# Token layout turned by the host, fp32 products for the convolution tiles, and half of the w_ada sums on TensorE

### Which function is being tuned?

```python
mod_lat = silu(c) @ w_ada + b_ada              # six rows of 1024: sh1, sc1, gt1, sh2, sc2, gt2
mod_ctx = silu(c_ctx) @ w_ada + b_ada
h_lat = rms_norm(x_lat, g_pre_mix) * (1 + sc1) + sh1
h_ctx = rms_norm(x_ctx, g_pre_mix) * (1 + csc1) + csh1
# token_mixer: gate and value columns of w_in -> a * sigmoid(gate) -> depthwise conv, width 31
#              -> LayerNorm -> swish; q, k, v columns -> windowed attention, also over 256 context keys
y = concat([conv, attention]) @ w_out
x = x + gt1 * rms_norm(y, g_post_mix)
h = rms_norm(x, g_pre_ffn) * (1 + sc2) + sh2
# peer_ffn: queries, two top-16 searches a head, 128 experts a token:
f = sum over picks of (softmax weight * gelu(h . u_emb[idx])) * v_emb[idx]
out = x + gt2 * rms_norm(f, g_post_ffn)
```

### What does the change do?

- The host hands the tokens over turned (`xt`: two halves of 416 tokens, channels on the partitions) and rolled so that the core's 158 convolution tokens come first. The turns on TensorE go. The mean squares are sums over partitions by TensorE products with ones; the reciprocal root is then a row of 416 values on each partition, and VectorE multiplies each of 8 channel blocks of each half by it.
- The tokens are modulated and split in three groups: the 158 convolution tokens, the other 258 of the first half, and the second half.
- The 8 convolution tiles are fp32 products, with no split of weights and no wait for split tokens. They load into six buffers.
- The last third of w_ada (`sum_last`, 8 blocks) is summed on TensorE between the k and v pieces. The middle third is still summed on VectorE, all eight blocks before the first score; its blocks load after those of the last third, through the same four buffers.
- The gate rows are made on all four pairs before y is read; those of the last third come from one partition each.

```diff
-            first = groups[0][1] // P
+            for i in range(4):
+                load_tokens(i)
             for k in range(KD):
                 sp.dma_start(ada_first[k], io["w_ada"][k * P:(k + 1) * P, 0:2 * D]).then_inc(ada_first_in[k], 16)
...
             def load_mod(m):
-                half, k = divmod(m, KD)
+                k = m % KD
                 if m < ADAS:
                     sp.wait_ge(ada_mm, m + 1)
+                elif m < KD + ADAS:
+                    sp.wait_ge(last_mm, m - ADAS + 1)
                 else:
-                    sp.wait_ge(macc_done, m - ADAS + 1)
-                c0 = (2 + 2 * half) * D
+                    sp.wait_ge(macc_done, m - ADAS - KD + 1)
+                c0 = (4 if m < KD else 2) * D
...
-            for m in range(ADAS, EARLY + ADAS):
+            for m in range(ADAS, 2 * KD):
                 load_mod(m)
...
-            for m in range(EARLY + ADAS, NADA):
-                load_mod(m)
...
+            def project_conv(tile_range):
+                for i in tile_range:
+                    wait_tile(pe, i)
+                    if last_in_bank(i) is not None:
+                        wait_read(pe, last_in_bank(i))
+                for k in range(KD):
+                    if 0 in tile_range:
+                        pe.wait_ge(modulated, k + 1)
+                    for i in tile_range:
+                        last = nc.tensor.matmul(bank(bank_of[i])[:, 0:SPAN], raw_of(i)[:, k * P:(k + 1) * P],
+                                                x_t[0][:, k, 0:SPAN], start=(k == 0), stop=(k == KD - 1))
+                        if k == KD - 1:
+                            last.then_inc(piece_mm, 1)
...
+            def sum_last(k):
+                out = bank(SUM_BANK)
+                if k == 0:
+                    pe.wait_ge(brow_in, 16)
+                    for j in range(4):
+                        nc.tensor.matmul(out[32 * j:32 * j + 32, :], ident[:, 0:32],
+                                         macc[:, 2 + j // 2, (j % 2) * HALF:(j % 2 + 1) * HALF], start=True, stop=False)
+                pe.wait_ge(ada_in[k % ADAS], 16 * (k // ADAS + 1))
+                for j in range(4):
+                    last = nc.tensor.matmul(out[32 * j:32 * j + 32, :], silu_c[:, k, :],
+                                            ada[:, k % ADAS, j * HALF:(j + 1) * HALF], start=False, stop=(k == KD - 1))
+                last.then_inc(last_mm, 1)
...
+        SUM_AFTER = {9: 0, 11: 1, 13: 2, 15: 3}
+        SUM_AFTER_V = {0: 4, 1: 5, 2: 6, 3: 7}
...
             for t in range(CA):
                 project_v(t)
+                sum_last(SUM_AFTER_V[t])
                 i = tiles.index(("q", t))
                 wait_split(pe, i)
                 project(number[("q", t, OWN0)], 1, i, OWN)
-                if t == 1:
+                if t == 2:
                     pe.wait_ge(conv_done, CC)
                     mean_of(conv, 0, mean_mm)
...
             def normalise_tokens(g):
-                t0, t1 = groups[g][0] // P, -(-sum(groups[g]) // P)
...
-                c.then_wait(v, nc.vector.reciprocal(rstd[:, t0:t1], std[:, t0:t1]))
-                for t in range(t0, t1):
-                    r = KEY_ROWS[t]
-                    nc.vector.tensor_scalar(x_sb[0:r, t, :], x_sb[0:r, t, :], rstd[0:r, t:t + 1], None,
-                                            ALU.mult).then_inc(xn_done, 1)
+                c.then_wait(v, nc.vector.reciprocal(rstd_rows[g], rstd_rows[g]))
+                for k in range(KD):
+                    nc.vector.tensor_tensor(x_t[g][:, k, :], x_t[g][:, k, :], rstd_rows[g], ALU.mult).then_inc(xn_done, 1)
+
+            def square_later():
+                for k in range(KD):
+                    v.wait_ge(x_in[4 + k // 2], 16)
+                    nc.vector.tensor_tensor(later_sq[:, k, :], x_t[1][:, k, :], x_t[1][:, k, :],
+                                            ALU.mult).then_inc(later_squared, 1)
...
             for n in range(KD):
                 split(n)
-            split_weights(1)
-            split_weights(2)
+            gated(0)
+            square_later()
+            gated(1)
+            for n in range(KD, 2 * KD):
+                split(n)
+                if n == KD + 4:
+                    gated(2)
+            split_weights(NCONV)
+            gated(3)
+            split_weights(NCONV + 1)
             normalise_tokens(1)
-            for n in range(NCONV):
-                if n >= 1:
-                    split_weights(n + RING - 1)
-                if n % 2 == 1:
-                    gated(n // 2)
-                for m in TURNS_AFTER.get(n, ()):
-                    split(m)
+            split_weights(NCONV + 2)
+            for n in range(2 * KD, 3 * KD):
+                split(n)
...
-            for m in range(MODS_BEFORE_CENTRED, EARLY):
+            for m in range(MODS_BEFORE_CENTRED, KD):
                 add_mod(m)
             v.wait_ge(cstd_done, 1)
...
                 if g < PAIRS:
                     normalise(2 * g + 1)
-                if g >= 2:
-                    add_mod(EARLY + g - 2)
-            add_mod(EARLY + PAIRS - 1)
-            for m in range(2):
+                if g == PAIRS - 1:
+                    for m in range(3):
+                        gate_row(m)
+            for m in range(3, MODB):
                 gate_row(m)
-            for m in range(EARLY + PAIRS, NADA):
-                add_mod(m)
...
-        own["xs"] = np.concatenate([x[rows].reshape(LAT, D), a["ctx"][0]])
+        latents = np.roll(x[rows].reshape(LAT, D), PAD - GRID_W, axis=0)
+        keys = np.concatenate([latents, a["ctx"][0]])
+        own["xt"] = keys.T.reshape(KD, P, 2, FIRST).transpose(2, 1, 0, 3)
+        own["x_own"] = latents[OWN0:OWN0 + OWN]
```

More of the change, by code:

```diff
@@ L177, in build @@
         RING = 3
+        part_at = wide.at
         w_part = wide.take(RING, 2, D, dt=BF16)
+        wide.at = part_at
+        w_more = wide.take(RING, D)
         wide.again()
@@ L182, in build @@
         wq_first = wide.take(2, D)
-        slab = region("slab_reg", TT * D)
-        x_sb = slab.take(TT, D)
+        BIAS_A = 5
+        slab = region("slab_reg", max(KD * KEYS, KD * D_NA + BIAS_A * LAT))
+        x_t = [slab.take(KD, FIRST) for _ in range(2)]
         slab.again()
         wv_part = slab.take(KD, 2, D_NA, dt=BF16)
-        BIAS_A = 5
         bias_a = slab.take(BIAS_A, LAT)
@@ L195, in build @@
         k_sb = qkv.take(CA, KEYS)
+        v_at = qkv.at
         v_sb = qkv.take(TT, D_NA)
+        qkv.at = v_at
+        later_sq = qkv.take(KD, FIRST)
+        qkv.at = v_at + TT * D_NA
         q = qkv.take(CA, OWN)
@@ L220, in build @@
         att = conv_reg.take(CA, OWN)
+        last_rows = conv_sq.rearrange("p c n -> p (c n)")
+        rstd_rows = [a.rearrange("p c n -> p (c n)")[:, 0:FIRST] for a in (conv_sq, conv_out)]
         conv_std = sb("conv_std", OWN)
@@ L300, in build @@
         ones_set = sem("ones_set")
-        x_in = [sem(f"x_in{t}") for t in range(TT)]
+        x_in = [sem(f"x_in{i}") for i in range(KD)]
         ada_in = [sem(f"ada_in{i}") for i in range(ADAS)]
@@ L312, in build @@
         mod1_done = sem("mod1_done")
-        tr_mm = sem("tr_mm")
         modulated = sem("modulated")
         h_hi = sem("h_hi")
+        h_hi_act = sem("h_hi_act")
         h_lo = sem("h_lo")
-        w_in = [sem(f"w_in{i}") for i in range(RAWS)]
+        w_in = [sem(f"w_in{i}") for i in range(RAWS + RING)]
         w_hi = sem("w_hi")
@@ L385, in build, with tokens @@
         dve = sem("dve")
-        groups = [(0, 3 * P), (3 * P, KEYS - 3 * P)]
-        turns = [(g, k) for g in range(2) for k in range(KD)]
+        groups = [(0, 0, SPAN), (0, SPAN, FIRST), (1, 0, KEYS - FIRST)]
+        turns = [(g, k) for g in range(3) for k in range(KD)]
+        HI_ON_ACT = [2 * KD + k for k in range(1, KD, 2)]
+        def tokens(n):
+            g, k = turns[n]
+            which, a, b = groups[g]
+            return x_t[which][:, k, a:b]
         tiles = [(kind, c) for c in range(CC) for kind in ("gate", "value")]
@@ L425, in wait_split, with slot_of, before_in_slot, wait_tile @@
         def wait_split(engine, i):
-            engine.wait_ge(w_lo, i + 1)
+            engine.wait_ge(w_lo, i - NCONV + 1)
+        def slot_of(i):
+            return i % (RAWS + RING) if i < NCONV else i % RAWS
+        def before_in_slot(i):
+            return max((j for j in range(i) if slot_of(j) == slot_of(i)), default=None)
+        def wait_tile(engine, i):
+            engine.wait_ge(w_in[slot_of(i)], 16 * sum(slot_of(j) == slot_of(i) for j in range(i + 1)))
         def raw_of(i):
-            raw = w_raw[:, i % RAWS]
+            raw = w_raw[:, slot_of(i)] if slot_of(i) < RAWS else w_more[:, slot_of(i) - RAWS]
             return raw.rearrange("p (k n) -> p k n", k=2) if tiles[i][0] == "v" else raw
@@ L489, in _ @@
                 load_tile(i)
-            for t in range(first, TT):
-                load_tokens(t)
+            for i in range(4, KD):
```

(62 more changed lines are left out.)

152 lines of the change are left out of this document (80 added, 72 removed).

### What did one profiled run look like?

How to read it: one execution, slowest core, us unless ns; L and a number is a source line. 1 busy time by engine, 2 the same in 40 slices (tenths; PEclk the granted TensorE clock), 3 DMA queues, 4 the chain that set the end, 5 groups by cost and what they waited for, 6 DMA issues and landing times.

```text
span 636.4 us, 5902 instructions; the slowest of 8 cores (630.1 to 636.4 us)
## 1 busy us (share of the span) xinstructions
PE 469.4 (74%) x1844; PEld 233.1 (37%) x1844; DVE 373.4 (59%) x991; ACT 168.7 (27%) x397; POOL 125.4 (20%) x139
## 2 busy tenths in 40 slices
PE   2468899997997567686777688588767756767655
PEld 0038655654554543242333334234322222222222
DVE  0059899986887865555545655555555553444342
ACT  1168442225413211311311311221221131111112
POOL 2000000000000332323323232323232232222200
PEclk9997999999999978889889898979898898898987
DMA  8994978496969899999999999999999999999980
GB/s 235 340 309 118 313 265 267 145 299 229 343 213 316 289 315 336 339 341 342 326 331 342 342 338 344 330 332 339 341 346 343 328 334 324 334 346 340 342 306 34
DMA packets 30433, 192.46 MB, mean 302 GB/s; under 512 B 3329, under 2 KB 3585, under 8 KB 9793
## 3 DMA queue, kind: packets, MB, share of 16 engines
q0 software_dynamic: 18432, 134.23, 62.2%
q1 hardware_dynamic: 11970, 57.86, 27.8%
HBM read 191.55 MB, written 0.52 MB: 302 GB/s over the span
## 4 chain that ended last, share of the span: by engine, by line
DMA 57%; DVE 17%; PE 15%; issue 6%; ACT 2%; SPq 2%; POOL 0%; DVEq 0%
DMA ada_reg<-in_peer_uv,idx 24%; DMA wide_reg<-in_peer_uv,idx 19%; PE ps L776 9%; DMA macc<-in_peer_uv,idx 7%; DMA wide_reg<-in_w_in_t 5%; DVE conv_reg L1124 5%; DVE macc L1110 4%; PE ps L576 2%; DMA ada_reg<-in_w_ada 2%; DVE wide_reg L1051 2%; DVE wide_reg L1073 1%; PE ps L663 1%; SPq L468 1%; SPq L476 1%; DVE slab_reg L1051 1%
## 5 line engine op out<-in xcount | busy, mean ns | idle before, releaser
L1424 DVE CUSTOM_DVE_ANT_0 wide_reg<-wide_reg,ps 128x1024 f32<-128x1024 f32 x63 | 76.9, 1221 | 95.6 <-DMA wide_reg<-in_peer_uv,idx 95.6
L1027 POOL DMA_INDIRECT ada_reg<-in_peer_uv,idx x52 | 49.0, 943 | 323.1 <-DVE idx L1364 211.5
L1424 DVE CUSTOM_DVE_ANT_0 wide_reg<-ada_reg,ps 128x1024 f32<-128x1024 f32 x52 | 63.5, 1221 | 74.4 <-DMA ada_reg<-in_peer_uv,idx 74.4
L776 PE MATMUL ps<-wide_reg 128*128 128x512 f32 x132 | 66.3, 645 | 27.4 <-ACT wide_reg L972 27.4
L776 PE MATMUL ps<-ada_reg,conv_reg 128*128 128x512 f32 x112 | 64.0, 727 | 27.8 <-ACT conv_reg L972 27.8
L1027 POOL DMA_INDIRECT wide_reg<-in_peer_uv,idx x63 | 59.3, 942 | 113.2 <-PE ps L776 111.9
L776 PE MATMUL ps<-wide_reg,conv_reg 128*128 128x512 f32 x120 | 61.5, 658 | 17.8 <-ACT conv_reg L972 17.8
L776 PE MATMUL ps<-ada_reg,wide_reg 128*128 128x512 f32 x96 | 49.4, 662 | 21.1 <-ACT wide_reg L972 21.1
L576 PE MATMUL ps<-wide_reg 128*128 128x158 bf16 (+2 forms) x480 | 56.8, 281 | 5.8 <-DVE wide_reg L1073 4.2
L776 PEld LDWEIGHTS ps<-wide_reg 128*128 128x128 f32 x132 | 26.7, 210 | 67.8 <-ACT wide_reg L972 37.3
L978 ACT ACTIVATE conv_reg<-conv_reg 128x2 f32<-128x2 f32 x64 | 13.0, 203 | 143.5 <-DVE conv_reg L1424 143.5
(11 more groups left out here) (186 smaller groups left out, 547.1 us busy)
## 6 DMA issues: line engine op xcount, KB each, us to landing
ada_reg<-in_w_ada SPq DMA_DIRECT2D x20, 1024.0 KB, 8.8
wide_reg<-in_w_in_t SPq DMA_DIRECT2D x20, 512.0 KB, 6.8
wide_reg<-in_w_out SPq DMA_DIRECT2D x4, 1024.0 KB, 14.3
qkv_reg<-in_wq_t SPq DMA_DIRECT2D x4, 1024.0 KB, 26.4
slab_reg<-in_xs SPq DMA_DIRECT2D x6, 512.0 KB, 22.4
qkv_reg<-in_w_ada SPq DMA_DIRECT2D x3, 1024.0 KB, 22.0
slab_reg<-in_wq_t SPq DMA_DIRECT2D x3, 1024.0 KB, 16.9
slab_reg<-in_bias SPq DMA_DIRECT2D x5, 288.0 KB, 8.2
```

Source lines behind the costliest of these rows:

```text
L776: last = nc.tensor.matmul(bank(F_BANKS + h), diag[n % DIAGS], uv_buf[n % PAIR_BUFS][:, D + h * HALF:D + (h + 1) * HALF], start=(n == 0), s ...
L1027: pool.indirect_dma_start(uv_buf[n % PAIR_BUFS], None, io["peer_uv"], bass.IndirectOffsetOnAxis(ap=idx[:, n:n + 1], axis=0)).then_inc(uv_i ...
L1424: nc.vector.tensor_tensor_reduce(prod, uv_buf[n % PAIR_BUFS][:, 0:D], banks(Y_BANKS), 1.0, 0.0, ALU.mult, ALU.add, dots[:, n:n + 1]).then_ ...
```

### What were the times without the change?

| what | value |
|---|---|
| time, median of 3 runs | 638.99 us |
| the profiled execution's own time | 638.19 us |
| its span on the slowest core (core 3) | 636.4 us |
| spans of the eight cores | 630.1 to 636.4 us |
| granted clock, mean of the cores | 0.920 to 0.940 |
| PE, DVE, ACT, POOL busy | 469.4, 373.4, 168.7, 125.4 us |
| chain that ended last | DMA 57%, DVE 17%, PE 15%, issue 6% |
| gathers' queue | 134.23 MB, 62.2% of 16 engines' span |

### What happened to the run time?

Slower: a run takes 4.9% more time than it did.

With the change the kernel takes 670.79 us (median of 4 runs; 639.5 us before on the same chip). It is slower: the ratio to the kernel before is 1.0491, with a 95% interval of 1.0467 to 1.0514. One of the four runs of each kernel was a slow one, some 17 to 20 us above its others, and is left out of the ratio. The time lies 31 us above the kernel before, all of it ahead of the gathers.

What follows compares the result with a forecast made beforehand. VectorE, w_ada loads and TensorE were to take turns bounding the first 216 us, with the DMA-filled gathers behind unchanged. Plus 7 us ahead of the first score and minus 11 behind gave 4 us less: 635 us, range 628 to 642.

Steps and rivals of the forecast that it cites:

- The delay ahead of the first score: Ahead of the first attention score: the wait of 9.9 us for w_ada blocks gets longer, plus 7 us.
- The gain behind it: Among and behind the heads: seven `add_mod` of 2.35 us go, five in the chain, minus 11.8 us; about 1 us returns.
- The first tap: VectorE ahead of the taps: loses 8.5 us of low parts, gains new token work; taps start within 2 us of before.
- TensorE's eighth sum: Last third of w_ada on TensorE: the eighth sum, needed by the middle third's fourth block, comes at about 131 us.
- VectorE's last one: Middle third's sums on VectorE: five blocks and one product after the eighth sum end near 151 us, against 144.1 before.
- The last q piece: TensorE ahead of the first score: the last q piece, at 131.86 us before, hardly moves.
- TensorE pays about 8 us for the eight sums: TensorE's sums of the last third of w_ada: about 8 us, from 24 such products that kept it busy 5.59 us.
- The forecast's strongest rival: Heads to y: their own chain starts 8 us later, gives back only three sums, 641 us; chance of slower 0.22.
- all of this new work at some 3 us: VectorE ahead of the taps: eight squarings, full-width products with the root and a reciprocal of 416 columns, some 3 us.

### Why was the prediction wrong?

The forecast was 4 us less, 635 us in a range of 628 to 642 us. The kernel became 31 us slower (ratio 1.0491). The place was right, the 216 us ahead of the gathers, and so was one part of the main cost: the middle third of w_ada loads behind the last third and holds the first attention score. Three steps were wrong. The delay ahead of the first score was put at 7 us and is 31 us, because TensorE's wait for a late block was put at nothing. The gain behind it was put at 11 us, and there is none. The first tap was to stay within 2 us and comes 10 us later. The first is the largest: with the gain as forecast the kernel would still have been 20 us slower.

**The main cause.** The first attention score comes 31 us late, and most of that is the new handling of w_ada. Summing the last third of w_ada on TensorE, with its blocks first through a ring of four buffers and those of the middle third behind them, costs about 23 us: done alone on the kernel before, this w_ada part gave 1.0372 of its time (668.5 us beside 645.2 us), while the new front alone, turned tokens and fp32 convolution products, gave 1.0134 (654.3 us). VectorE reads the first score at 176.5 us instead of 145.6 us. With the middle third's loads and sums left out it reads it at 165.8 us, as soon as TensorE has it. So 20 of the 31 us are TensorE's own lateness, and 11 us are the middle third's. The late front has a share in the first: without it the late block described below was issued at 107.2 us, with it at 112.6 us. Two waits for blocks stand behind the 31 us.

- *The loads stand behind tiles in the issue queue.* The forecast took the fifth block of the last third as there when TensorE asks for it. It is issued at 112.6 us, though its buffer is free at 78.9 us, because the loads of the last weight tiles stand ahead of it in the in-order queue and wait for low parts made between the taps. It lands at 126.3 us, together with three others that were issued with it; TensorE stands idle for 11.0 us, and every later sum moves with it. With four such loads issued earlier, and nothing else changed, the time fell from 1.0491 to 1.0303 of the kernel before, 12 us, and TensorE's fifth sum came at 116.9 us instead of 126.4 us.
- *The middle third comes last.* The forecast had TensorE's eighth sum at 131 us and VectorE's last one, which needs blocks behind it, near 151 us. They end at 152.8 and 175.0 us. From the one to the other it is 22.2 us against the forecast's 20, so this step was sized about right. (By the forecast's own rows, nine loads in 23.8 us and one product of 2.35 us, it comes to 16 or 17 us, not 20.) What failed is the eighth sum, 22 us late. In the kernel before, TensorE ended the v piece ahead of that place at 132.0 us. To this come 3.8 us, as the first v piece starts later (the first four sums and the seed with the biases took 5.3 us of TensorE ahead of it), the pause of 11.0 us, and 5.1 us for the last four sums. Some 0.6 us more are the first q piece at the lower clock. The last q piece, which was hardly to move from 131.9 us, starts at 152.7 us.

  Behind the eighth sum the chain holds 7.3 and 10.0 us of loading; VectorE itself is idle there for 7.6 and 3.0 us. The wait of 9.9 us that the forecast expected to grow was of this kind too: VectorE was idle for 2.9 us in all ahead of the first score. With the middle third's loads and sums left out the time was 1.0305 of before, 12 us under the whole change. This run and the one with four loads earlier shorten the wait for the same first score, so their 12 us may overlap; no run took away both.

That TensorE pays about 8 us for the eight sums came true by luck (8.5 us where the clock is full). The forecast scaled 24 recorded products in 5.59 us, and its 8 us fit 24 as three quarters of the work. But the trace records eight products for one block, so the 24 were three blocks of the eight, up to 1.94 us each, and eight blocks would be 15 us by that row. The sums of the last third ran at 1.06 us a block.

**The gain among the heads.** The forecast took off 11.8 us for sums that no longer stand in VectorE's chain between the heads and y, and gave 1 us back for gate rows. This is what made its sum a gain. From the first score to the read of y it took 48.6 us before and takes 52.1 us after, without any sum there. With the w_ada part alone done on the kernel before it takes 51.9 us, so the new front is not the reason. The sums before hid behind TensorE, whose timeline is full beside them. TensorE's last v piece and its last products of y, before:

```profile
149.64 5.37 PE L576 MATMUL ps<-slab_reg,wide_reg 128*64 128x512 bf16 x24
...
172.34 1.95 PE L635 MATMUL ps<-macc,ones 128*128 128x512 f32 x4
...
184.75 7.13 PE L696 MATMUL ps<-wide_reg,conv_reg 128*128 128x512 f32 x16
```

and after:

```profile
181.97 6.39 PE L614 MATMUL ps<-slab_reg,wide_reg 128*64 128x512 bf16 x24
...
204.93 2.74 PE L709 MATMUL ps<-macc,ones 128*128 128x512 f32 x6
...
212.78 1.02 PE L709 MATMUL ps<-macc,ones 128*128 128x512 f32 x2
213.73 1.13 PE L709 MATMUL ps<-conv_reg,ones 1*128 1x512 f32 x4
...
220.24 1.13 PE L709 MATMUL ps<-conv_reg,ones 1*128 1x512 f32 x4
221.30 7.13 PE L770 MATMUL ps<-wide_reg,conv_reg 128*128 128x512 f32 x16
```

From the end of the last v piece to the end of y it is 36.9 us before (155.0 to 191.9) and 40.0 us after (188.4 to 228.4). The products for gate rows in that stretch take 1.95 us before and 6.02 us after, 4.1 us more, since all of them now stand ahead of y. If these are taken off in full, the seven sums were worth 1 us there, and 2.3 us more at the end, where y was read 2.4 us after TensorE had made it (0.1 us after the change). This is read from the two timelines; no run left the sums out alone. A chain through VectorE named the sums, but the parallel one through TensorE was within 3.3 us of it. Sums are not free among the heads either: with five of them put there, mostly in pairs, and the gate rows behind them, the first score came at 165.1 us. But the stretch to y grew to 61.7 us, and the time, 1.0469 of before, is not clearly below that of the whole change.

The forecast's strongest rival had y held by the heads' own chain, at 641 us. It named the right mechanism for the lost gain, though it still gave 7 us for three sums, on top of a delay ahead of the first score that was 23 us too small.

**The front.** The forecast had the taps start within 2 us of where they did. They start at 85.4 us instead of 75.5 us, and the front part alone cost 9 us. The convolution products are not the reason. A tile of eight fp32 products takes 2.3 to 2.4 us at full clock where 24 bf16 products took 1.83 us, but the last one ends at 64.3 us, where it ended near 71 us before. VectorE holds the taps: in its fixed order the second half's tokens come first. It waits 5.9 us for ScalarE's last sigmoid, which stands behind a cast for a tile that is still loading and a table load of 1.28 us. Even so it reads the last gate product at 69.5 us, 5 us earlier than before the change. What stands between that and the taps is new: it needs 2.74 us for a reciprocal of 416 columns and 4.11 us for eight products, and then splits eight blocks at the pace at which ScalarE modulates them, until 84.9 us. In the kernel before, the taps started right behind the last gate product (74.7 and 75.5 us). The forecast put all of this new work at some 3 us, which is the size of the reciprocal alone, and nothing for waits in between. That ScalarE's queue kept its order is what the Trainium skill says in "PSUM — Partial Sum Buffer", section "Engine vs sequencer instructions": ScalarE's and VectorE's queues are strict FIFO. The trace agrees: the sigmoid runs at 69.05 us, its products having ended with the seventh tile near 62 us. With the front alone and two of ScalarE's casts moved behind the modulation, the taps came 1.3 us earlier, which is within what profiles of one front differ by, and the time was 1.0238 of before with an interval of 1.0130 to 1.0346. So the front's 9 us are not resolved further by a run; that they are mostly the tokens' work ahead of the taps is read from the trace.

**The clock.** The mean granted clock fell from 0.920 to 0.940 down to 0.885 to 0.907, which looks like a cause. About 0.02 of that, by the estimate in the last section, is no real fall. The front part alone has it too (0.883 to 0.904) at a cost of 9 us, and the w_ada part alone keeps 0.910 to 0.928 at a cost of 23 us. So the clock is not the main cause. In rows it costs some 1.5 us behind TensorE's first pause (the fifth sum takes 1.93 us and the q piece 2.09 us, where later ones take 1.06 and 1.53 us). It costs some 2.5 us behind the second pause, from 167 to 179 us, in which TensorE waits for the late first score: the second pair's scores take 3.15 us and the last v piece 6.39 us, where they took 1.67 and 5.37 us.

### What carries over to other kernels?

Work taken off an engine inside a chain gives back only what the next longest chain leaves free: before a row of the chain is counted as gain, look at the other engine's timeline beside it for idle time. When a consumer with few buffers gets a new, earlier user, follow each load to the moment at which its buffer comes free and to what stands ahead of it in the issuing queue; here the order of four loads was worth 12 us. When work is moved to another engine, ask what else then waits for its place in a fixed order: here eight sums of 8.5 us in all, and what loads around them, cost 23 us. And a loading stretch in a chain is not the idle time of the engine behind it.

### What did the runs show of the hardware?

Early on, the granted clock in the rows and the durations of the products do not agree. Both kernels sum the first third of w_ada from 20 to 40 us; the rows of that window (window, length, busy us of PE, PEld, DVE, ACT and POOL with counts, granted clock, DMA share, GB/s), before and then after:

```profile
20.00:40.00 20.00, 10.43 (x44) 1.77 (x45) 3.65 (x6) 6.12 (x9) 0.00 (x0) 1.00 1.00 345
```

```profile
20.00:40.00 20.00, 12.54 (x52) 1.93 (x52) 1.93 (x4) 0.59 (x1) 0.00 (x0) 0.51 0.99 334
```

By these rows TensorE ran at full clock before and near the lower of its levels, 1.2 GHz, after. The sum of one block (eight recorded products; start, duration) says otherwise, before and then after:

```profile
28.27 1.94 PE L543 MATMUL ps<-qkv_reg,silu_c 128*32 128x512 f32 x8 [1.08 <-DMA qkv_reg<-in_w_ada]
```

```profile
17.52 1.06 PE L582 MATMUL ps<-ada_reg,silu_c 128*32 128x512 f32 x8 [2.00 <-DMA ada_reg<-in_w_ada]
20.63 1.94 PE L582 MATMUL ps<-ada_reg,silu_c 128*32 128x512 f32 x8 [2.04 <-DMA ada_reg<-in_w_ada]
```

After the change a block takes 1.06 us while the granted clock is 1.00 (up to 20 us, behind 7.3 us of the new squares' sums), and 1.94 us at 0.50 (22.5 to 40 us). In the kernel before, all eight blocks take 1.93 to 1.94 us from 9.7 us on, at a granted clock that the rows give as 1.00. So up to 40 us it ran no faster than the kernel after, and its 1.00 there is not to be trusted. The same is seen with the w_ada part alone (1.93 to 1.94 us at 1.00). Counting 30 us at one half takes 0.02 off its mean granted clock, by estimate.

With the front part alone the row shows 0.60. In "TensorE: Matmul & The Clock Gate", section "What's actually happening", the Trainium skill says that the clock gate has only two measured settings, half and full rate; a share of 0.60 over 20 us is then a mixture of both. The trace agrees: the block at 21.6 us takes 1.06 us and those from 25.2 us on take 1.94 us. The loads bound that stretch (DMA share 1.00 and 0.99), so it cost nothing that shows: the sums of the first third end at 38.3 us before and 38.4 us after. The convolution products behind them started at 41.5 us, with a granted clock of 0.62 from 40 to 50 us.
